# Weights-stationary products grouped by width: eight of 512 columns, then eight of 256

## What was changed

The eight blocks of a tile are walked twice: once for the 512-column products with `whi`, once for the 256-column products with `wlo`. The waits for activations (`ready`) stand in the first walk. Counts, operands, the bank and the place of `w_used` are the same.

```diff
                 s = c % SPL
                 for i in range(kn):
                     if ready:
                         ready(k0 + i)
-                    hi, lo = (w[:, s, i * P:(i + 1) * P] for w in (whi, wlo))
                     both = act[:, k0 + i, :, :].rearrange("p h n -> p (h n)")
-                    pe.matmul(bank[:, :], hi, both, start=start and i == 0, stop=stop and i == kn - 1)
-                    mm = pe.matmul(bank[:, 0:T], lo, act[:, k0 + i, 0, :], start=False, stop=stop and i == kn - 1,
-                                   skip_group_check=True)
+                    pe.matmul(bank[:, :], whi[:, s, i * P:(i + 1) * P], both, start=start and i == 0, stop=stop and i == kn - 1)
+                for i in range(kn):
+                    mm = pe.matmul(bank[:, 0:T], wlo[:, s, i * P:(i + 1) * P], act[:, k0 + i, 0, :], start=False,
+                                   stop=stop and i == kn - 1, skip_group_check=True)
                 mm.then_inc(w_used, 1)
```

## The program it belongs to

```python
proj = x @ w_in[l]                       # (256, 2048) @ (2048, 8192): q, k, v, u, g_att, g_ssm
...
y_att = neighbourhood_attention(...) @ w_na_out[l]
...
y_s = y_s * sigmoid(y_s @ w_glu[l] + b_glu[l])
y_ssm = y_s @ w_s5_out[l]
mix = (g_att * y_att + g_ssm * y_ssm) @ w_out[l]
h = layer_norm(alpha * x + mix)
ff = (silu(h @ w_ffn_gate[l]) * (h @ w_ffn_up[l])) @ w_ffn_down[l]      # hidden width 5632
x = layer_norm(alpha * h + ff)
```

## Baseline

| what | before |
|---|---|
| device time, median of 3 runs | 1462.56 us (1450.74 to 1463.41) |
| device time of the profiled execution | 1463.29 us |
| its span | 1461.5 us |
| TensorE busy | 1407.5 us (96%) |
| TensorE weight loads | 1204.8 us (82%) |
| VectorE busy | 958.6 us (66%) |
| ScalarE busy | 721.5 us (49%) |
| mean granted TensorE clock | 0.987 |
| chain that ended last: L1472, L1473, L1485 to L1487 | 36%, 18%, 8% each |

### Profiler output for the unedited kernel

How to read it: one execution, slowest core, us unless ns; L and a number is a source line. 1 busy time by engine, 2 the same in 40 slices (tenths; PEclk the granted TensorE clock), 3 DMA queues, 4 the chain that set the end, 5 groups by cost and what they waited for, 6 DMA issues and landing times.

```text
span 1461.5 us, 23307 instructions
## 1 busy us (share of the span) xinstructions
PE 1407.5 (96%) x8928; PEld 1204.8 (82%) x8928; DVE 958.6 (66%) x1216; ACT 721.5 (49%) x1025; POOL 221.1 (15%) x182
## 2 busy tenths in 40 slices
PE   7898999999999999999899999999999999999994
PEld 6787888888888888887788888888888888888883
DVE  7979778977886668855755555555555554545545
ACT  5354555455553785534544444444444444343332
POOL 2784224422310000000021121000000000000002
PEclk9999999999999999999999999999999999999997
DMA  8665555555555568666365565565666566666662
GB/s 282 189 201 153 150 155 162 148 169 152 147 175 158 159 202 288 187 192 197 114 186 188 179 191 181 189 183 188 241 187 186 186 187 191 194 191 194 193 193 81
DMA packets 87691, 266.38 MB, mean 182 GB/s; under 512 B 13760, under 2 KB 22080, under 8 KB 87104
## 3 DMA queue, kind: packets, MB, share of 16 engines
q1 hardware_dynamic: 84080, 261.96, 57.8%
q10 hardware_dynamic: 3536, 3.38, 0.7%
HBM read 260.19 MB, written 5.11 MB: 182 GB/s over the span
## 4 chain that ended last, share of the span: by engine, by line
PE 85%; DVE 13%; ACT 1%; issue 0%; DMA 0%; ACTq 0%; SPq 0%; DVEq 0%
PE bank L1472 36%; PE bank L1473 18%; PE bank L1485 8%; PE bank L1487 8%; PE bank L1486 8%; DVE wlo L931 4%; PE bank L1546 1%; PE bank L1567 1%; PE bank L1515 1%; PE bank L1577 1%; DVE sb L1166 1%; DVE sb L1177 1%; DVE mt L1085 1%; DVE mt L1087 1%; PE bank L1593 1%; PE bank L1528 1%
## 5 line engine op out<-in xcount | busy, mean ns | idle before, releaser
L931 DVE TENSOR_TENSOR wlo<-raw,whi 128x1024 fp32r<-128x1024 f32 x464 | 588.1, 1269 | 391.5 <-ACT whi L530 387.8
L1472 PE MATMUL bank<-act,whi 128*128 128x512 f32 x2304 | 824.0, 402 | 10.7 <-DVE wlo L931 10.6
L530 ACT ACTIVATE whi<-raw 128x1024 fp32r<-128x1024 f32 x464 | 491.0, 1058 | 453.7 <-PE bank L1473 231.5
L1473 PE MATMUL bank<-act,wlo 128*128 128x256 f32 x2304 | 647.3, 281 | 0.0
L1472 PEld LDWEIGHTS bank<-act,whi 128*128 128x128 f32 x2304 | 434.5, 189 | 116.7 <-DVE wlo L931 10.5
L1473 PEld LDWEIGHTS bank<-act,wlo 128*128 128x128 f32 x2304 | 436.8, 190 | 0.2
L1485 PE MATMUL bank<-whi,mid 128*128 128x512 f32 x352 | 137.0, 389 | 0.0
L1486 PE MATMUL bank<-wlo,mid 128*128 128x512 f32 x352 | 136.9, 389 | 0.0
L1487 PE MATMUL bank<-whi,mid 128*128 128x512 f32 x352 | 136.9, 389 | 0.0
L518 POOL TENSOR_TENSOR hp<-hp,lnrow 128x512 f32<-128x512 f32 x3 | 5.0, 1665 | 546.2 <-ACT hp L923 546.2
L1485 PE MATMUL bank<-whi,act 128*128 128x512 f32 x192 | 76.5, 399 | 3.1 <-DVE wlo L931 3.1
(11 more groups left out here) (159 smaller groups left out, 1327.0 us busy)
## 6 DMA issues: line engine op xcount, KB each, us to landing
raw<-wstream SPq DMA_DIRECT2D x464, 512.0 KB, 3.6
lnrow<-lnrows SPq DMA_DIRECT2D x4, 1024.0 KB, 5.9
xraw<-xT SPq DMA_DIRECT2D x8, 256.0 KB, 6.1
bcn<-bc_rows SPq DMA_DIRECT2D x8, 256.0 KB, 3.5
bm<-bias SPq DMA_DIRECT2D x8, 256.0 KB, 4.1
tb<-lag_dram SPq DMA_DIRECT2D x32, 64.0 KB, 3.7
hp<-xtok SPq DMA_DIRECT2D x4, 512.0 KB, 4.6
out<-hp SPq DMA_DIRECT2D x8, 256.0 KB, 2.3
```

The costliest lines, as they stand in the source:

```text
L530: act.activation(whi[:, c % SPL, :], raw[:, c % RAW, :], ACT.Copy).then_inc(hi_ready, 1)
L931: dve.tensor_tensor(wlo[:, c % SPL, :], raw[:, c % RAW, :], whi[:, c % SPL, :].bitcast(F32), ALU.subtract).then_inc(lo_ready, 1)
L1472: pe.matmul(bank[:, :], hi, both, start=start and i == 0, stop=stop and i == kn - 1)
L1473: mm = pe.matmul(bank[:, 0:T], lo, act[:, k0 + i, 0, :], start=False, stop=stop and i == kn - 1, skip_group_check=True)
```

## Forecast, written ahead of the run

TensorE was taken to bound the kernel where the change acts. Gains of 8.2 us (feed-forward), 1.9 (output and GLU) and 4.5 (head loop) made -14.6 us; less 1 us for waits, the forecast was 1449 us, range 1438 to 1466.

## Measured

About level: a run takes 0.41% less time than it did.

| | before | after |
|---|---|---|
| device time, median of 20 runs | 1462.55 us (1450.74 to 1463.62) | 1454.25 us (1453.16 to 1455.12) |
| device time of the profiled execution | 1463.29 us | 1454.12 us |
| its span | 1461.5 us | 1452.3 us |
| granted TensorE clock | 0.987 | 0.986 |

The ratio of after to before is 0.9959, 95% interval 0.9944 to 0.9974: 0.4% faster. The medians differ by 8.3 us, 0.57%; the ratio is smaller because four of the 20 runs before lay between 1450.7 and 1453.2 us and the rest at 1458 us or above, while no run after is more than 1.1 us from the median.

The account below looks back on a forecast made before the run.

Parts of the forecast that it names:

- alternating costs 6.7 ns a pair: Weights-stationary tiles: a 512- and 256-column pair takes 353.3 ns alternating, 346.7 ns without the cost of changing width.
- the forecast's own sum: One pair without alternating cost: two overheads of 13.3 ns and 768 columns at the full clock make 346.7 ns.
- seven of eight pairs would be free of the excess: Each grouped tile: gives back seven of eight 6.7 ns costs, 47 ns a tile; 8.2 us over 176 feed-forward tiles.
- The strongest rival: Low runs: eight weight loads can't hide behind 256 columns, 190 ns each, not 120; about 1610 us; slower by over 1%: 0.08.
- The forecast's argument against it: Against unhidden loads in low runs: products with a full-size weight load each follow one another at 118 ns.
- The allowance for waits: 1 us taken off the gain for head-loop waits and activation waits that low products no longer fill.
- The first 16 tiles, counted as nothing: Tiles at the kernel's start: no gain, since loads and splits set their pace.

## Afterwards

### Why the prediction was wrong

**The direction and the stage were right.** The forecast was 1449 us (1438 to 1466), 13.6 us or 0.9% faster; measured were 1454.25 us, 8.3 us less by the medians, and a ratio of 0.9959 (0.9944 to 0.9974), 0.4%. The gain lies in dense TensorE stretches, above all the feed-forward. The wait for split weights ahead of the 512-column products is 10.6 us in both profiles.

**The step that failed: "alternating costs 6.7 ns a pair", taken as one constant and multiplied by 312 tiles.** The forecast took 353.3 ns a pair from one stretch of the feed-forward as the price of the alternating order everywhere. The main cause of the measured outcome is that the alternating order has two self-repeating rhythms, 346.5 and 353.3 ns a pair, and the grouped order a single one of 349.2 ns in dense stretches. The quick rhythm has no cost of alternating at all by the forecast's own sum, which put 346.7 ns on a pair without it. In the profiled execution the feed-forward ran in the slow one, so grouping gave 4.2 ns a pair there, 5.8 us; the stage became 6.9 us shorter, but 1.0 us of that is its first tile, which ran in part at the lower clock level before (granted clock 0.71 over 5.8 us) and not after (1.00). In the head loop (the S5 scan and attention heads, with 96 tiles between them) both rhythms occur before (346 ns a pair at 344 us, 354 at 383 us), only 40 of the 96 tiles follow directly on another, and grouping gave 0.4 us instead of 4.5. When the unchanged kernel was profiled once more, its feed-forward happened to run at 346 ns a pair: 491.1 us for the stage instead of 500.5, and 1452.31 us in all, faster than the grouped kernel's median. Against 1460.39 us for the kernel before on the same chip, the kernel took 1456.19 us with grouping in the feed-forward alone (ratio 0.9975, 0.9953 to 0.9997), and 1459.66 us with grouping everywhere but there (0.9997, 0.9973 to 1.0020), no gain that can be told from zero.

**The size of the gain in the dense stages was too large as well.** The forecast supposed that seven of eight pairs would be free of the excess, 47 ns a tile. Measured were 33 ns a tile, in the feed-forward behind its first tile and in the output and GLU projections. The grouped tile has its own transient: after a low run (the eight 256-column products) the next distances are 233, 236, 229, 233, 230, and only then 227 ns, 27 ns a tile over 226.7; against that the first low product is 7 ns quicker. That leaves 20 ns a tile, where the forecast left the excess of one pair, 6.7. With the low products widened to 512 columns every distance in the dense stretch was 226 or 227 ns, in the alternating order too, so the excess comes from short products, and it stays for about five products behind a run of them. It isn't a fixed sum for each change of width: with four high, four low, four high and four low products a tile, a pair cost 350.8 ns, where a fixed sum gave 350.0.

**The strongest rival was half right in its mechanism.** It said that loads in a row behind 256 columns can't be hidden and would cost 190 ns each. They cost 119 to 120. The forecast's argument against it was a group of 64-column products that it read as 118 ns apart. That is their busy time over their count; their starts are mostly 109 to 113 ns apart, and they are plain float32 and not fp32r, so that it fitted was in part luck. The rival's price of 1610 us was loosely summed, too: its 0.5 us on each of 312 tiles would be 1619. And something other than columns does pace a low run: with 128 columns instead of 256 the distances fell only to about 112 ns. The loads of the weights are the likely pace. The Trainium skill, page "TensorE: Matmul & The Clock Gate", section "LDWEIGHTS (loading the stationary operand)", puts a load at its number of columns over 1.2 GHz, which makes 107 ns for 128 columns, an estimate by that page. The 109 to 115 ns between the narrow products lie 2 to 8% above it; the records of the loads themselves are longer, 188 to 190 ns in the profiles of before and after.

**The allowance for waits was in part there.** Of the 1 us set aside for waits of the head loop and for activation waits, 0.6 us is there: TensorE's wait for VectorE ahead of the attention products on `qk` grew from 13.8 to 14.4 us, and halved what the head loop's tiles had gained, 1.2 us. Its cause is not shown. The first 16 tiles, counted as nothing, read 0.6 us less, but the unchanged kernel profiled again reached the head loop 1.4 us earlier than at first (110.0 us against 111.4), so differences of this size are no sign of the change.

**The verdict by time is smaller than the median says.** About a fifth of the executions before (12 of 62) are quick ones, 1450.7 to 1453.8 us. The grouped kernel's median is 8 us below the usual execution beside it and 0.5 to 3.5 us above a quick one. What it brings beyond that is a steady time: 1453.16 to 1455.12 us over 20 runs, on one chip.

What is left open: what decides the rhythm at the start of a stretch, and by which path a short product slows the next five. That a low run isn't paced by its columns was shown; that the weight loads pace it is the likely reading, as above. That they are also the cause of the slow 512-column distances is argued from the narrow products, which raised the high run from 230 to 237.5 ns a product, and not shown.

### What to carry to other kernels

Before a distance between instructions is multiplied by thousands, read it in several stretches of the trace and look for a repeating pattern: one stretch showed 353 ns a pair, another of the same instructions 346. Where the times of the old kernel fall into two clusters, find out which one the profile shows before forecasting from it. Here, reordering products of unequal width bought 4 ns a pair against the slow rhythm and lost 3 against the quick one; a product of half the width bought 6 ns a pair, where its columns alone would have bought 52. And before a gain is put down to a change, look whether the clock fell elsewhere: 1.0 of the 9.2 us between the two spans was such a shift.

### What the runs showed of the hardware that was not expected

- A dense stream of the same alternating TensorE products settled into one of two exact periods, two pairs in 693 ns or three pairs in 1060 ns, and kept it for about 490 us, at a granted clock of 1.00 in both.
- In fp32r, consecutive 512-column products, each with its own 128x128 weight load, start 226.7 ns apart at a granted clock of 1.00. The Trainium skill, page "TensorE: Matmul & The Clock Gate", section "Back-to-back issue gap", gives two figures for 512 columns: about 216 ns (N over 2.4 GHz and 2.5 ns more) for the gap without weight loads counted, and about 131 ns for a sustained stream of loads and products. Here 226.7 ns were measured, above both, and the measurement decides.
- A 128-column product with its own 128x128 weight load took about 112 ns in a run, and a 256-column one 119 to 120: half the columns, 6% less time.
